# Two chained blocks with a mixture of experts: job results stay in slot order and leave by an indirect transfer

**Profile.** One profiled execution on the slowest core, in us unless ns is written; L12 is line 12 of the kernel. 1 busy time (PEld: TensorE's weight loads), 2 busy tenths in 40 slices (PEclk: granted clock), 3 DMA queues, 4 the chain that ended last, 5 costly groups with the idle time before them and its releaser, 6 DMA issues.

```text
span 2338.1 us, 35040 instructions
## 1 busy us (share of the span) xinstructions
PE 2297.4 (98%) x12235; PEld 1970.1 (84%) x12235; DVE 1611.2 (69%) x1896; ACT 1201.5 (51%) x1230; POOL 229.4 (10%) x107
## 2 busy tenths in 40 slices
PE   9999999999999999999999999999999999999997
PEld 9999788888888878888888888887877778788786
DVE  2999776656565544445586755576468888888887
ACT  4445355444444434435544544443466767767676
POOL 4898101000000000000100000000010000000000
PEclk9999899999999999999999999999999999999999
DMA  7665366666666645554676666654539989899895
GB/s 197 178 174 165 111 195 174 186 192 185 190 186 191 185 162 194 186 195 162 199 214 191 168 189 188 188 170 164 197 129 349 353 319 381 321 355 356 317 381 205
DMA packets 445277, 511.04 MB, mean 219 GB/s; under 512 B 12252, under 2 KB 407188, under 8 KB 410132
## 3 DMA queue, kind: packets, MB, share of 16 engines
q1 hardware_dynamic: 443844, 504.31, 66.9%
q0 software_dynamic: 1104, 5.79, 0.7%
q10 hardware_dynamic: 272, 0.20, 0.0%
HBM read 508.16 MB, written 2.10 MB: 218 GB/s over the span
## 4 chain that ended last, share of the span: by engine, by line
PE 89%; DVE 4%; ACT 2%; issue 2%; DMA 2%; POOL 1%; DVEq 0%; ACTq 0%; SPq 0%; POOLq 0%
PE ps L2271 25%; PE ps L2187 17%; PE ps L2276 13%; PE ps L2478 8%; PE ps L2495 6%; PE ps L2483 4%; PE ps L2347 2%; PE ps L2106 2%; PE ps L2088 2%; PE ps L2089 2%; DVE wlo L1231 2%; ACT whi L671 1%; DVE ps L1310 1%; PE ps L2200 1%; POOL wlo L519 1%
## 5 line engine op out<-in xcount | busy, mean ns | idle before, releaser
L1231 DVE TENSOR_TENSOR wlo<-raw,whi 128x2048 fp32r<-128x2048 f32 x440 | 1007.1, 2290 | 279.3 <-ACT whi L671 209.4
L671 ACT ACTIVATE whi<-raw 128x2048 fp32r<-128x2048 f32 x292 | 559.0, 1914 | 370.9 <-PE ps L2187 202.1
L2271 PE MATMUL ps<-xT,whi 128*128 128x512 f32 x2656 | 638.8, 392 | 5.3 <-DVE xT L1673 4.3
L2271 PEld LDWEIGHTS ps<-xT,whi 128*128 128x128 f32 x2656 | 488.4, 189 | 99.7 <-issue 4.5
L678 ACT ACTIVATE whi<-raw 128x2048 fp32r<-128x2048 f32 x184 | 353.3, 1920 | 161.7 <-PE ps L2478 94.8
L2276 PEld LDWEIGHTS ps<-xT,wlo 128*128 128x128 f32 x2656 | 343.5, 192 | 14.3
L2276 PE MATMUL ps<-xT,wlo 128*128 128x256 f32 x2656 | 347.8, 283 | 0.0
L932 ACT ACTIVATE wk<-ps 128x256 f32<-128x256 f32 x184 | 68.8, 383 | 452.4 <-PE ps L2276 452.3
L2187 PE MATMUL ps<-whi,act 128*128 128x512 f32 x1120 | 271.2, 395 | 2.4 <-ACT act L850 2.4
L2478 PE MATMUL ps<-whi,moe_r 128*128 128x512 f32 x1024 | 256.1, 392 | 0.6 <-issue 0.6
L2187 PEld LDWEIGHTS ps<-whi,act 128*128 128x128 f32 x1120 | 214.1, 191 | 50.0 <-ACT act L850 4.2
(11 more groups left out here) (310 smaller groups left out, 1933.3 us busy)
## 6 DMA issues: line engine op xcount, KB each, us to landing
raw<-in_w_in SPq DMA_DIRECT2D x72, 1024.0 KB, 5.5
raw<-in_w_exp_gate SPq DMA_DIRECT2D x64, 1024.0 KB, 4.8
raw<-in_w_exp_up SPq DMA_DIRECT2D x64, 1024.0 KB, 4.8
raw<-in_w_exp_down SPq DMA_DIRECT2D x64, 1024.0 KB, 4.8
raw<-in_ffn_w_gate SPq DMA_DIRECT2D x44, 1024.0 KB, 5.6
raw<-in_ffn_w_up SPq DMA_DIRECT2D x44, 1024.0 KB, 5.6
raw<-in_ffn_w_down SPq DMA_DIRECT2D x44, 1024.0 KB, 4.7
raw<-in_conv_w_in SPq DMA_DIRECT2D x32, 1024.0 KB, 6.2
```

Source lines behind the costliest of these rows:

```text
L671: fn(whi[:, s % 2, :], raw[:, s % RING, :], ACT.Copy).then_inc(hi_ready, 1)
L1231: V.tensor_tensor(wlo[:, s % 2, :], raw[:, s % RING, :], whi[:, s % 2, :], ALU.subtract).then_inc(lo_ready, 1)
L2271: mm(ps[:, bank, :], whi[:, s % 2, at:at + P], xT5[:, k0 + k, :], start=(k == 0), stop=False)
```

**Old kernel.**

- median of 3 runs: 2337.51 us (2330.51 to 2338.01)
- profiled execution, its own time: 2339.88 us
- span in the profile: 2338.1 us
- TensorE (PE) matmul busy: 2297.4 us (98%)
- VectorE (DVE) busy: 1611.2 us (69%)
- ScalarE (ACT) busy: 1201.5 us (51%)
- GpSimd (POOL) busy: 229.4 us (10%)
- HBM read: 508.16 MB
- chain that ended last: PE 89%, DVE 4%, ACT 2%, issue 2%, DMA 2%, POOL 1%

**Task.**

```python
# h: 256 x 2048, after the mixer of the second block
x = rms_norm(h, norm_ffn_g)
p_group = softmax(x @ w_rg + b_rg)           # 4 groups, the best one is taken per token
pe, e_idx = top_k(softmax(logits of that group's 4 experts), 2)
gate = p_group[best] * pe / sum(pe)          # 16 experts, two of one group per token
hid = silu(x @ w_gate[e]) * (x @ w_up[e])    # 2048 -> 512
h = h + sum_e (hid * gate[e]) @ w_down[e]    # 512 -> 2048
out = rms_norm(h, norm_final_g)
```

**Modification.**

- A job's result is not scattered. The raw rows of `h` for its slots, which the gathering matmul makes anyway, are kept (`rowB`, then `rowA`); four additions `z_chunk` add them to the result in PSUM, in slot order, while the next job's panels run.
- The final norm is taken on the slot rows: squares on ScalarE, sum, root and inverse, and four scalings (`z_out`) on VectorE, behind the next job's panels.
- GpSimd sends the 128 rows by an indirect transfer; each row's place is carried by two small matmuls with `Sel`, and an empty slot points past the end and is dropped. The gain `norm_final_g` has its own tile.
- The gathering works on `h` itself instead of `h` times gain and row scale; each job multiplies the gathered rows by both on VectorE (`scaled_row`), before they are turned. GpSimd's products of `h` and the gain go away.
- The last job is written out after the loop, without a gathering behind it.
- GpSimd makes the low halves of the first two expert panels, and ScalarE their high halves earlier.

```diff
-        yh = moe_r[:, 2 * KT * P:2 * KT * P + 2 * D].rearrange("p (o c) -> p o c", o=2)
+        moe_o = nc.alloc_sbuf_tensor_at("moe_o", [P, 2 * D], F32, offset=arena_at + 4 * 2 * KT * P)
+        orow, gF = moe_o[:, 0:D], moe_o[:, D:2 * D]
+        rowA, rowB = h[:, 0, :], h[:, 1, :]
+        osq = [tmp[:, 1, 2 * DE:2 * DE + BANK], tmp[:, 1, 2 * DE + BANK:2 * DE + 2 * BANK], wk[:, BANK:2 * BANK], wk[:, 2 * BANK:3 * BANK]]
...
+            pool.iota(sti[:, 3:3 + TOK], pattern=[[-P, TOK]], base=2 * T, channel_multiplier=-1).then_inc(tri_ready, 1)
+
+            for s in range(2):
+                pool.wait_ge(hi_ready, MOE + s + 1)
+                pool.tensor_tensor(wlo[:, s, :], raw[:, s, :], whi[:, s, :], ALU.subtract).then_inc(lo_pool, 1)
+            pool.wait_ge(ssq_ready, 22 + TOK * NC)
+            pool.dma_start(gF, norm_final_g_2.rearrange("(a d) -> a d", a=1).to_broadcast([P, D])).then_inc(final_in, 16)
+
+            def send(jb):
+
+                pool.wait_ge(idx_ready, jb + 1)
+                pool.wait_ge(o_done, jb * NC + NC)
+                pool.indirect_dma_start(out[0, :, :], bass.IndirectOffsetOnAxis(ap=sti[:, 5:6], axis=0), orow, None,
+                                        bounds_check=T - 1, oob_is_err=False).then_inc(out_done, 16)
+
+            for jb in range(GROUPS):
+                send(jb)
+            pool.wait_ge(jobs_ready, 1)
+            extra = nc.gpsimd.value_load(sti[0:1, 0:1], min_val=GROUPS, max_val=GROUPS + 1)
+            with pool.If(extra > GROUPS):
+                send(GROUPS)
...
                     row_root(0)
+                    hi(MOE, 0)
+                    hi(MOE, 1)
...
+                    a.wait_ge(add_done, 16 + t * NC + q + 1)
+                    fn(tH[:, t, q * BANK:(q + 1) * BANK], h[:, t, q * BANK:(q + 1) * BANK], ACT.Copy).then_inc(thi_ready, 1)
+
+            def raw_row(count, q, bank=0):
 
                 a.wait_ge(gath_done, count + (q + 1))
-                fn(tok_rows[:, q * BANK:(q + 1) * BANK].rearrange("s (k p) -> s k p", p=P),
-                   ps[:, bank, :].rearrange("s (p k) -> s k p", p=P), ACT.Copy).then_inc(rows_ready, 1)
+                fn(rowB[:, q * BANK:(q + 1) * BANK], ps[:, bank, :], ACT.Copy).then_inc(raw_rows, 1)
+
+            def rows_home(jb, half):
+
+                a.wait_ge(raw_rows, jb * 4 + 4)
+                at = ds(half * (D // 2), D // 2)
+                fn(rowA[:, at], rowB[:, at], ACT.Copy).then_inc(row_home, 1)
+
+            def z_square(count, c):
+
+                a.wait_ge(z_done, count + c + 1)
+                fn(osq[c], orow[:, c * BANK:(c + 1) * BANK], ACT.Square,
+                   accum_out=st[:, SSQ + c:SSQ + c + 1]).then_inc(z_sq, 1)
+
+            def z_root(count):
+                a.wait_ge(z_sum, count)
+                root(st[:, SS:SS + 1], st[:, RT:RT + 1], 1.0 / D, st[:, EPS_AT:EPS_AT + 1])
...
-            def result_hi(count=None):
-
-                for c in range(NC):
-                    if count is not None and c < NC - 1:
-                        a.wait_ge(y_full, count + c + 1)
-                    elif count is not None:
-                        a.wait_ge(mm_done, jobs * JOB + MOE)
-                    fn(yh[:, 0, c * BANK:(c + 1) * BANK], ps[:, 4 + c, :], ACT.Copy).then_inc(y_hi, 1)
...
+                    rows_home(jb, e)
...
-            def result_lo(count, chunks=range(NC)):
-                for c in chunks:
-                    v.wait_ge(y_hi, count + (c + 1))
-                    V.tensor_tensor(yh[:, 1, c * BANK:(c + 1) * BANK], ps[:, 4 + c, :], yh[:, 0, c * BANK:(c + 1) * BANK],
-                                    ALU.subtract).then_inc(y_lo, 1)
-
-            def take(t, count, chunks=range(NC), bank=4):
-
-                for c in chunks:
-                    v.wait_ge(scat_done, count + (NC * t + c + 1))
-                    hc = h[:, t, c * BANK:(c + 1) * BANK]
-                    V.tensor_tensor(hc, hc, ps[:, bank + c, :], ALU.add).then_inc(add_done, 1)
+            def slot_info(jb):
+                v.wait_ge(info_done, jb + 1)
+                V.tensor_copy(st[:, INFOS:INFOS + 2], ps[:, 3, 0:2]).then_inc(info_copied, 1)
+                v.wait_ge(info_copied, jb + 1)
+
+            def scaled_row(count, q):
+
+                v.wait_ge(raw_rows, count + (q + 1))
+                V.scalar_tensor_tensor(out=tok_rows[:, q * BANK:(q + 1) * BANK].rearrange("s (k p) -> s k p", p=P),
+                                       in0=rowB[:, q * BANK:(q + 1) * BANK].rearrange("s (p k) -> s k p", p=P), scalar=st[:, INFOS:INFOS + 1],
+                                       in1=gB[:, q * BANK:(q + 1) * BANK].rearrange("s (p k) -> s k p", p=P),
+                                       op0=ALU.mult, op1=ALU.mult).then_inc(rows_ready, 1)
+
+            def slot_index(jb):
+                if not isinstance(jb, int):
+                    v.wait_ge(out_done, jb * 16)
+                V.tensor_scalar(st[:, INFOS + 2:INFOS + 3], st[:, INFOS + 1:INFOS + 2], -1.0, float(2 * T), ALU.mult, ALU.add).then_inc(idx_sub, 1)
+                v.wait_ge(idx_sub, jb + 1)
+                V.tensor_copy(sti[:, 5:6], st[:, INFOS + 2:INFOS + 3]).then_inc(idx_ready, 1)
+
+            def z_chunk(c, own_too=False):
+                z = V.tensor_tensor(orow[:, c * BANK:(c + 1) * BANK], ps[:, 4 + c, :], rowA[:, c * BANK:(c + 1) * BANK], ALU.add)
+                z.then_inc(z_done, 1)
+
+            def z_total(count):
+                v.wait_ge(z_sq, count * NC)
+                V.reduce_sum(st[:, SS:SS + 1], st[:, SSQ:SSQ + NC], AX_X).then_inc(z_sum, 1)
+
+            def z_inverse(count, done=None):
+                v.wait_ge(root_ready, count + 14)
+                V.reciprocal(st[:, RS:RS + 1], st[:, RT:RT + 1]).then_inc(z_scale, 1)
+
+            def z_out(c):
+                at = ds(c * BANK, BANK)
+                V.scalar_tensor_tensor(out=orow[:, at], in0=orow[:, at], scalar=st[:, RS:RS + 1], in1=gF[:, at],
+                                       op0=ALU.mult, op1=ALU.mult).then_inc(o_done, 1)
...
                     hidden(n + e * 12, 16, e + (SLOTW + 1), jb * PER + e + 2)
+                    if not first:
+                        v.wait_ge(z_scale, jb)
+                        z_out(e * 2 + 0)
                     expert_lo(n + e * 12, 18)
+                    if not first:
+                        z_out(e * 2 + 1)
                     expert_lo(n + e * 12, 19)
                     expert_lo(n + e * 12, 20)
                 gate_up(n, JOB - 16, jb * PER + PER, jb * PER + PER - 1)
+                slot_index(jb)
+                if more:
+                    slot_info(jb + 1)
+                    scaled_row(jb * 4 + 4, 0)
                 expert_lo(n, JOB - 8)
                 hidden(n, JOB - 8, SLOTW + PER - 1, jb * PER + PER)
+                if more:
+                    scaled_row(jb * 4 + 4, 1)
                 expert_lo(n, JOB - 7)
                 expert_lo(n, JOB - 6)
...
+            def job(jb, more=True):
                 n = jb * JOB + MOE
                 lo(n, 0)
-                result_lo(jb * 4, (0, 1))
                 lo(n, 1)
-                result_lo(jb * 4, (2, 3))
-                expert_lo(n, 2)
-                take(0, jb * 8, (0,))
-                expert_lo(n, 3)
-                take(0, jb * 8, (1, 2))
-                expert_lo(n, 4)
-                take(0, jb * 8, (3,))
-                expert_lo(n, 5)
+                v.wait_ge(mm_done, n)
+                v.wait_ge(row_home, jb * 2)
+                for c in range(NC):
+                    z_chunk(c)
+                    expert_lo(n, 2 + c)
                 silu_gate(jb * PER + 1)
-                take(1, jb * 8, (0,))
                 expert_lo(n, 6)
-                take(1, jb * 8, (1, 2))
+                z_total(jb)
                 expert_lo(n, 7)
-                take(1, jb * 8, (3,))
                 expert_lo(n, 8)
-                job_rest(jb, n)
-            result_lo(jobs * 4, (0, 1))
+                job_rest(jb, n, more=more)
+
+            with v.Fori(1, last) as jb:
+                job(jb)
+            job(last, False)
+            v.wait_ge(row_home, jobs * 2)
             for c in range(NC):
-                for t in range(TOK):
-                    v.wait_ge(fin_scat, 2 * c + t + 1)
-                    hc = h[:, t, c * BANK:(c + 1) * BANK]
-                    V.tensor_tensor(hc, hc, ps[:, 4 * (1 - t) + c, :], ALU.add).then_inc(fin_added, 1)
-                if c + 2 < NC:
-                    result_lo(jobs * 4, (c + 2,))
-
-            v.wait_ge(fin_sq, TOK * NC)
-            for t in range(TOK):
-                V.reduce_sum(st[:, SS + t:SS + t + 1], st[:, SSQ + NC * t:SSQ + NC * (t + 1)], AX_X).then_inc(fin_sum, 1)
-            for t in range(TOK):
-                v.wait_ge(root_ready, 14 + t + 1)
-                V.reciprocal(st[:, RS + t:RS + t + 1], st[:, RT + t:RT + t + 1]).then_inc(fin_scale, 1)
-            v.wait_ge(fin_scale, 1)
-            v.wait_ge(gain_in, 112)
```

(217 more changed lines are left out.)

43 lines of the change are left out of this document (13 added, 30 removed).

**Forecast.** The prediction took TensorE to bound the expert stage, with the loads next. Gains of 11.5 us in the stage, 7 at the end and 2 at the start summed to 20.5 us, so 2317 us, range 2308 to 2326.

**After the run.** About level: a run takes 0.27% less time than it did.

The changed kernel takes 2328.46 us (median of 20 executions, 2322.36 to 2334.52); the kernel before took 2334.99 us in the executions beside it (2330.51 to 2340.03). The ratio is 0.9973, with a 95% interval from 0.9965 to 0.9982: faster, by 6.5 us instead of the 20.5 forecast.

What follows compares the result with a forecast made beforehand.

Steps and rivals of the forecast that it cites:

- faster by over 0.3%: Outcome class for the whole kernel, given a chance of 0.88, against 0.05 for within 0.3% and 0.07 for slower.
- Work taken off TensorE in the stage comes back nearly whole: Expert stage: removing three jobs' scatter matmuls (10.9 us) and the transposes of the selection was to gain 11.5 us.
- The loads have only about a twentieth to spare: Expert stage: DMA engines stood at 0.95, so loads would become the limit after TensorE; no time was given.
- sum, root and inverse: New tail after the last job: these steps of the final norm were to take 0.9 us of about 3.1 us.
- No new wait: VectorE in the expert jobs: twelve passes a job dropped, about as many added behind the panels, so no new wait expected.
- The end: Tail after the last full group of panel matmuls: 18.5 us was to become 11.5, a gain of 7 us.
- the forecast's counter-case: Row pipeline at job ends delays low halves and the last indirect write costs over 20 us, giving 2346 us.
- The start: Start of the expert stage: less VectorE work and sooner loads, less an extra scaling pass, were to gain 2 us.

**Why the prediction was right in its direction and wrong in its size.**

The change was forecast to gain 20.5 us and gained 6.5 (ratio 0.9973). The forecast gave "faster by over 0.3%" a chance of 0.88; the measured 0.27% lies just inside the 0.3%, to which it gave 0.05. The main cause is in the middle jobs: taking the scatter off TensorE moved them by nothing, 414.8 us before and 414.8 after between the same two panels (the 46th and the 184th of the 192 expert panels), because the gain was used up twice: by table loads that the new square root in each job brings to ScalarE, and by panel loads that had no room for a quicker TensorE. With the roots in the jobs replaced by a copy the same stretch took 409.1 us, with the panel loads halved 405.9, with both 401.5; and with both the whole kernel stood at 0.9919 of the kernel before, 18.9 us less, close to the 20.5 forecast.

- **"Work taken off TensorE in the stage comes back nearly whole" (11.5 us): wrong, this is the step that failed.** TensorE was busy for all of the 110 us that the forecast looked at (1890 to 2000 us), at full granted clock, but this view counts an engine as busy while an instruction is in it, and it shows the last engine of a chain as full although those behind it are nearly full too. At the head of a job, where the scatter stood, the gain was real: the first nine panels of a job took 27.0 us instead of 30.5, and 25.2 without the root. The other 39 panels took 118.4 us instead of 115.0. The kernel before with only its 48 scatter matmuls left out, 10.9 us of TensorE, took 2329.24 us (0.9981): 4.4 us came back. There the next limit was a third one, VectorE: TensorE waited for its low halves 7.1 us in the middle stretch instead of 3.8, and ScalarE waited only 1.9 us for panels.
- **"The loads have only about a twentieth to spare": named as the limit, but neither sized nor drawn into the sum.** A twentieth of 414.8 us is 21 us, more than the 11.5 that were to be gained, and yet the loads were late: ScalarE had no wait for a panel in the middle stretch before, and 34 waits of 34.9 us after. A panel is 12 matmuls, 2.7 us at 1.81 us for eight, and a 1 MB panel took 4.8 us to land with a ring of four buffers. Halving the loads did nothing for the kernel before (1.0006) and took the changed one from 0.9973 to 0.9944, 6.8 us. It shortens both the traffic and the time to landing (about 6 to 3.5 us), so whether the bandwidth or the turn of four buffers is the tighter limit stays open.
- **The square root inside the jobs: overlooked.** The forecast gave "sum, root and inverse" 0.9 us, as in the tail before, where the table is loaded ahead by a dummy call, and put nothing for it in the jobs. In a loop that uses the sigmoid one root made five loads of 1.283 us a job, 15 in all. Replacing three roots gave 4.0 us by ratio with full loads (0.9973 to 0.9956) and 5.8 us with halved ones (0.9944 to 0.9919), and 5.7 and 4.4 us in the middle stretch of the traces. All of it is at the head of the job, 1.9 us in each, where two of the five loads stand around the root; the three later ones cost nothing that shows. The Trainium skill, page "ScalarE: Activation LUTs", section "What ACT_TABLE_LOAD costs", has about 1283 ns for such a load; the trace agrees to the digit. It adds a drain of about 1380 ns; in this trace the root starts 0.02 us after its load ends, and a drain doesn't show. The Trainium skill, page "ScalarE activation tables: per-element evaluation and per-set limits", section "Table sets in the compiler and the runtime", says that the loads are placed per block; the loads at the head of each loop turn, ahead of a copy, agree with that.
- **"No new wait" for VectorE: right.** TensorE waited 2.7 us for low halves in the middle stretch, 3.8 before.
- **The end, 7 us: right in its total, 6.4, by two misses that cancel.** From the last full group of panel matmuls to the end took 12.1 us instead of 18.5. The forecast had 3.1 us of arithmetic and 8 for the write (which add up to 11.1, not to the 11.5 that it used). The arithmetic took 5.3, as two additions (1.28 us) and two products with the gain (0.89 us) stand in the chain besides the hand-overs between engines; the indirect write took 6.8, and not the 20 of the forecast's counter-case.
- **Left out of the sum: the last job gathers nothing.** The kernel before gathers rows for a job that never runs; the changed one drops those 16 matmuls (3.6 us) and 16 turns (1.8 us). The stretch from the 184th panel to the end fell by 11.8 us, 6.4 of it the tail and 5.4 this.
- **The start, forecast to gain 2 us: lost about 4 instead.** From GpSimd's `iota` at the head of the mixer's last matmul phase to the 46th expert panel the changed kernel took 259.7 us, and in no trace less than 259.0. The kernel before with its scatter left out and the kernel before with half loads both took 255.1. (Its own profiled execution took 260.7, of which some 4 us were transfers that came late in job 0 and in neither of the other two.) The high half of the first expert panel did start sooner, 95.7 us after the `iota` against 104.8. But the first rank matmul came 109.8 us after the `iota`, against 107.6 in those two, and from it to the first expert panel matmul it was 13.2 us, from 1718.16 to 1731.36, against 10.3; about 1 us came back later. The first rows pass through one engine more: `scaled_row` takes 1.13 us a pass, not the 0.75 of a contiguous one, and stands ahead of every turn. How much of the 4 us this pass makes wasn't tried by a run, nor what delayed the rank matmul.

The sum as measured, with 255.1 us for the start of the kernel before: +4.6 at the start, 0.0 in the middle, -11.8 at the end, 7.2 us gained by the traces against 6.5 by the medians. The changed rows' timeline (start, us, engine, line) that shows the long pass ahead of the first turn:

```profile
1725.79 0.60 ACT L1105 ACTIVATE h<-ps 128x512 f32<-128x512 f32 x1 [9.67 <-PE ps L2522]
1726.49 1.13 DVE L1908 SCALAR_TENSOR_TENSOR tmp<-h,st,gB 128x512 f32<-128x512 f32 x1 [2.46 <-ACT h L1105]
...
1727.68 0.66 PE L2534 MATMUL ps<-ident,tmp 128*128 128x128 f32 x4 [0.85 <-DVE tmp L1908]
```

**What to carry to other kernels.**

Before work is taken off a saturated engine, price the engines and the transfers next behind it, stretch by stretch. An average share doesn't tell the room: the DMA engines stood at 0.93 over the middle jobs, and yet a kernel quicker by less than 3% found its loads late; and at the head of each job VectorE stood next in the kernel before. When a norm moves into a loop that uses another function of ScalarE, count the table switches of the whole loop body, and look where in the loop they fall: three tiny roots cost about half of what the removed matmuls had been worth, all of it at the heads of the jobs. And compare stretches between marks in several traces, not two spans, when single executions spread by 12 us and the effect is half of that.

**What was not expected of the hardware.**

One square root of 128 elements made five table loads in a job (6.4 us of ScalarE), four of them after it, up to 53 us later (1949.33 against 1896.34), yet it lengthened the job by only 1.9 us. A pass over 128x512 with both inputs read at a stride took 1.13 us on VectorE where the same operation on contiguous data took 0.75 (L1934). The three indirect transfers in the middle of the stage took 13.6 to 13.8 us from issue to landing and the last one 4.4, yet dropping the rows of the first three left the time where it was within its interval.
